# One block of two layers: the convolution stage's falls, likeness and matrix stores reordered

## The diff under test

VectorE joins both falls in one operation by head (the sums are kept negated, and the exponential gets the sign); GpSimd's subtraction goes. ScalarE copies the likeness from PSUM to SBUF, GpSimd masks it (two multiplies) ahead of its multiply by the steps, and the side bank is free with the copy. The falls start one tile later, the store of a finished matrix and the next ahead rows' load are issued before the back rows' load, ScalarE does the exponential and the back falls at the head of its tile, and VectorE adds the back shares at the end of the same tile.

```diff
--- before.py
+++ after.py
@@ -1267,7 +1267,7 @@
         self.early.close()
 
 
-MIX_FIRST = 5
+MIX_FIRST = 6
 MIX_ROWS = 4
 MIX_UNITS = LT * SSD_G
 HG = SSD_H // SSD_G
@@ -1299,9 +1299,11 @@
         back_rows, shares = sb("back_rows", [P, HG, P]), sb("shares", [P, 2, HG, P])
         fall = work[:, 2:4, :].rearrange("p a (b h l) -> p (a b) h l", h=HG, l=P)
         alike = work[:, 1, 4 * CTX:4 * CTX + 4 * P].rearrange("p (b d l) -> p b d l", d=2, l=P)
+        plain = work[:, 1, 4 * CTX + 4 * P:4 * CTX + 6 * P].rearrange("p (b l) -> p b l", l=P)
         cum = a[:, :, :].rearrange("p t h -> p (t h)").rearrange("p (m h) -> p m h", h=SSD_H)
         rows_loaded = [sem(f"rows_loaded{b}") for b in range(MIX_ROWS)]
-        back_loaded, ahead_fallen, back_fallen, fallen, decayed = (sem(x) for x in ("back_loaded", "ahead_fallen", "back_fallen", "fallen", "decayed"))
+        back_loaded, back_fallen, fallen, decayed = (sem(x) for x in ("back_loaded", "back_fallen", "fallen", "decayed"))
+        alike_taken = sem("alike_taken")
         alike_ready, alike_masked, ahead_shared, shared, mixed = (sem(x) for x in ("alike_ready", "alike_masked", "ahead_shared", "shared", "mixed"))
         mix_stored = [sem(f"mix_stored{b}") for b in range(2)]
         block = ctx.enter_context(nc.Block(no_gpsimd_drain=True))
@@ -1343,12 +1345,14 @@
                 sp.dma_start(back_rows[:, :, :].rearrange("p h l -> p (h l)"), rows_of_unit(1, u)).then_inc(back_loaded, 16)
 
             def keep_mix(u):
-                if u + 3 < MIX_UNITS:
-                    load_back(u + 3)
                 sp.wait_ge(mixed, u + 1)
                 sp.dma_start(mix_rows[u], shares[:, u % 2].rearrange("p h l -> p (h l)")).then_inc(mix_stored[u % 2], 16)
                 if u + MIX_ROWS < MIX_UNITS:
                     load_rows(u + MIX_ROWS)
+                if u == 1:
+                    load_back(4)
+                elif 3 <= u < MIX_UNITS - 2:
+                    load_back(u + 2)
 
             for c in range(CONV_SLOTS, CONV_CHUNKS):
                 done = CONV_CHUNK * (c - CONV_SLOTS + 1)
@@ -1362,8 +1366,8 @@
                         load_rows(u)
                     load_back(0)
                     load_back(1)
-                if c == CONV_SLOTS + 2:
-                    load_back(2)
+                if CONV_SLOTS + 2 <= c <= CONV_SLOTS + 3:
+                    load_back(c - CONV_SLOTS)
                 if c > CONV_SLOTS + 2:
                     for u in range(2 * (c - CONV_SLOTS - 3), 2 * (c - CONV_SLOTS - 2)):
                         keep_mix(u)
@@ -1374,14 +1378,16 @@
 
         @block.gpsimd
         def _(pool):
-            def fall_together(u):
-                pool.wait_ge(ahead_fallen, u + 1)
-                pool.wait_ge(back_fallen, u + 1)
-                pool.tensor_tensor(fall[:, u % MIX_ROWS], fall[:, u % MIX_ROWS], back_rows[:, :, :], ALU.subtract).then_inc(fallen, 1)
+            def mask_alike(u):
+                pool.wait_ge(alike_taken, u + 1)
+                if u >= 2:
+                    pool.wait_ge(shared, u - 1)
+                for d, name in enumerate(("upto", "from")):
+                    pool.tensor_tensor(alike[:, u % 2, d], plain[:, u % 2], k.const(name), ALU.mult).then_inc(alike_masked, 1)
 
             def share_ahead(u):
                 c, g = u // SSD_G, u % SSD_G
-                pool.wait_ge(alike_masked, u + 1)
+                pool.wait_ge(alike_masked, 2 * (u + 1))
                 if u >= 2:
                     pool.wait_ge(mix_stored[u % 2], 16 * (u // 2))
                 pool.tensor_tensor(shares[:, u % 2], alike[:, u % 2, 0].unsqueeze(1).to_broadcast([P, HG, P]),
@@ -1395,9 +1401,8 @@
             for i in range(N_TILES):
                 for u in alike_at(i - 1):
                     mix(u)
-                for u in falls_at(i):
-                    fall_together(u)
                 for u in alike_at(i):
+                    mask_alike(u)
                     share_ahead(u)
 
         @block.tensor
@@ -1450,7 +1455,7 @@
                     if i >= R + 2:
                         pe.wait_ge(side_taken, i - R - 1)
                     if alike_at(i - 1):
-                        pe.wait_ge(alike_masked, alike_at(i - 1)[-1] + 1)
+                        pe.wait_ge(alike_taken, alike_at(i - 1)[-1] + 1)
                     for j in range(KD):
                         last = pe.matmul(side[:, i % 2, 0:CTX], w[:, j, m * P:(m + 1) * P], hcT[:, j, :], start=(j == 0), stop=(j == KD - 1))
                     last.then_inc(side_ready, 1)
@@ -1488,7 +1493,10 @@
                 b = vec[:, V_CONVB + tile:V_CONVB + tile + 1]
                 act.wait_ge(main_taken, i + 1)
                 act.activation(convolved(i), convolved(i), ACT.Silu, bias=b).then_inc(silued, 1)
+
+            def silu_c(i):
                 if i >= R:
+                    b = vec[:, V_CONVB + CONV_TILES[i]:V_CONVB + CONV_TILES[i] + 1]
                     act.wait_ge(side_taken, i - R + 1)
                     act.activation(xcw[:, i % 4, :], xcw[:, i % 4, :], ACT.Silu, bias=b).then_inc(silued_c, 1)
 
@@ -1513,7 +1521,7 @@
                 act.activation(dec[:, :, 32 * i:32 * i + 32], sums[i][:, 0:2 * N_SEG * 32].rearrange("p (m h) -> p m h", h=32), ACT.Exp).then_inc(exp_out, 1)
             for d, bank in enumerate((prod, side[:, 1, :])):
                 act.wait_ge(rows_summed, d + 1)
-                act.activation(cumT[:, d, :], bank[0:32, :], ACT.Copy).then_inc(rows_taken, 1)
+                act.activation(cumT[:, d, :], bank[0:32, :], ACT.Copy, scale=-1.0).then_inc(rows_taken, 1)
             act.activation(a[:, :, :].rearrange("p t h -> p (t h)"), sums[0][:, 0:2 * N_SEG * 32], ACT.Copy).then_inc(exp_out, 1)
             act.wait_ge(exp_out, 7)
             act.sem_inc(decays_ready, 1)
@@ -1523,22 +1531,31 @@
                 c, g = u // SSD_G, u % SSD_G
                 act.wait_ge(back_loaded, 16 * (u + 1))
                 for h in range(HG):
-                    ins = act.activation(back_rows[:, h, :], back_rows[:, h, :], ACT.Relu, scale=-1.0,
+                    ins = act.activation(back_rows[:, h, :], back_rows[:, h, :], ACT.Relu,
                                          bias=cum[:, N_SEG + c, g * HG + h:g * HG + h + 1])
                 ins.then_inc(back_fallen, 1)
 
             def decay(u):
                 act.wait_ge(fallen, u + 1)
-                act.activation(fall[:, u % MIX_ROWS], fall[:, u % MIX_ROWS], ACT.Exp).then_inc(decayed, 1)
+                act.activation(fall[:, u % MIX_ROWS], fall[:, u % MIX_ROWS], ACT.Exp, scale=-1.0).then_inc(decayed, 1)
+
+            def take_alike(i, n, v):
+                act.wait_ge(alike_ready, alike_at(i)[-1] + 1)
+                if v >= 2:
+                    act.wait_ge(alike_masked, 2 * (v - 1))
+                act.activation(plain[:, v % 2], side[:, (i + 1) % 2, n * P:(n + 1) * P], ACT.Copy).then_inc(alike_taken, 1)
 
             for i in range(N_TILES):
+                for v in falls_at(i - 1):
+                    decay(v)
+                for v in falls_at(i):
+                    back_falls(v)
                 silu(i)
+                for n_at, v in enumerate(alike_at(i)):
+                    take_alike(i, n_at, v)
+                silu_c(i)
                 if i > R:
                     take(i - 1)
-                for v in falls_at(i):
-                    back_falls(v)
-                for v in falls_at(i - 1):
-                    decay(v)
             take(N_TILES - 1)
             act.wait_ge(flip_taken, 2 * (N_TILES - R))
 
@@ -1590,21 +1607,14 @@
             link(dve.tensor_tensor(dt[:, :, :].rearrange("p t h -> p (t h)"), ln, pos, ALU.add))
             link(dve.tensor_tensor(a[:, :, :], dt[:, :, :], a_log[:, :].unsqueeze(1).to_broadcast([P, N_SEG, 64]), ALU.mult))
             dve.tensor_scalar(a[:, :, :], a[:, :, :], -1.0, None, ALU.mult).then_inc(a_ready, 1)
-            def ahead_falls(u):
+            def falls(u):
                 c, g = u // SSD_G, u % SSD_G
                 dve.wait_ge(rows_loaded[u % MIX_ROWS], 16 * (u // MIX_ROWS + 1))
+                dve.wait_ge(back_fallen, u + 1)
                 for h in range(HG):
-                    ins = dve.tensor_scalar(fall[:, u % MIX_ROWS, h, :], fall[:, u % MIX_ROWS, h, :], cum[:, c, g * HG + h:g * HG + h + 1], 0.0,
-                                            ALU.subtract, ALU.min)
-                ins.then_inc(ahead_fallen, 1)
-
-            def mask_alike(i, at_col, u):
-                dve.wait_ge(alike_ready, alike_at(i)[-1] + 1)
-                if u >= 2:
-                    dve.wait_ge(shared, u - 1)
-                for d, name in enumerate(("upto", "from")):
-                    ins = dve.tensor_tensor(alike[:, u % 2, d], side[:, (i + 1) % 2, at_col:at_col + P], k.const(name), ALU.mult)
-                ins.then_inc(alike_masked, 1)
+                    ins = dve.scalar_tensor_tensor(fall[:, u % MIX_ROWS, h, :], fall[:, u % MIX_ROWS, h, :], cum[:, c, g * HG + h:g * HG + h + 1],
```

(10 more changed lines are left out.)

## The program it belongs to

```python
xbc = silu(conv5(h @ w_in[:, xbc_columns]) + b)     # x | B | C
alike = B[c, g] @ C[c, g].T                         # 128 x 128, by group
fall = min(s_ahead[l] - s_ahead[m], 0) - max(s_back[m] - s_back[l], 0)
share = upto * alike * dt_ahead[m] + from_ * alike * dt_back[m]
mix[c, h] = share * exp(fall)                       # used by the scan that follows
```

## Baseline

| | |
|---|---|
| median of 3 (lowest, highest) | 3357.23 us (3356.68, 3359.36) |
| profiled execution, its span | 3363.13 us, 3361.3 us |
| granted clock of TensorE, mean | 0.948 |
| TensorE / VectorE / ScalarE / GpSimd busy, of the span | 89 / 37 / 17 / 14% |
| the stage's main products, first and last start | 546.4, 833.2 us |

### Its profile

How to read it: one execution, slowest core, us unless ns; L and a number is a source line. 1 busy time by engine, 2 the same in 40 slices (tenths; PEclk the granted TensorE clock), 3 DMA queues, 4 the chain that set the end, 5 groups by cost and what they waited for, 6 DMA issues and landing times. The chain is left out here.

```text
span 3361.3 us, 38535 instructions
## 1 busy us (share of the span) xinstructions
PE 2984.4 (89%) x15902; PEld 1684.8 (50%) x15902; DVE 1257.9 (37%) x2477; ACT 557.5 (17%) x1091; POOL 461.4 (14%) x326
## 2 busy tenths in 40 slices
PE   6997999988999998989999999987978789996995
PEld 5444775555545776534443443434437753544332
DVE  2235844688645444101101101114365553513113
ACT  2001711455012001000000000002023212301111
POOL 0005030254722330000000000001002200002001
PEclk9998999999999998999999999998989899997998
DMA  7722021342312124699999999995110130054996
GB/s 261 257 92 73 2 80 53 123 155 97 113 63 100 50 101 201 272 429 427 428 428 427 427 428 428 428 427 213 38 38 3 36 109 26 26 225 160 425 424 266
DMA packets 141429, 702.30 MB, mean 209 GB/s; under 512 B 18667, under 2 KB 46990, under 8 KB 108233
## 3 DMA queue, kind: packets, MB, share of 16 engines
q1 hardware_dynamic: 124601, 663.80, 49.3%
q10 hardware_dynamic: 11616, 27.92, 2.2%
q0 software_dynamic: 5040, 8.13, 0.7%
HBM read 697.32 MB, written 22.68 MB: 214 GB/s over the span
## 5 line engine op out<-in xcount | busy, mean ns | idle before, releaser
L2353 PE MATMUL ec_wide<-ec_ring,ec_xg 128*64 128x512 f32 x2048 | 456.2, 600 | 19.7 <-issue 15.5
L2353 PEld LDWEIGHTS ec_wide<-ec_ring,ec_xg 128*64 128x64 f32 x2048 | 147.2, 138 | 308.4 <-issue 304.2
L2387 PE MATMUL ec_acc<-ec_ring,ec_hidT 128*64 128x512 f32 x1024 | 232.0, 608 | 30.7 <-DMA ec_ring<-in_w_exp_down 29.9
L2512 DVE TENSOR_SCALAR ec_xg<-ec_piece,ordered 128x128 f32<-128x128 f32 x64 | 21.9, 405 | 567.5 <-PE ec_piece L2401 567.5
L2387 PEld LDWEIGHTS ec_acc<-ec_ring,ec_hidT 128*64 128x64 f32 x1024 | 81.6, 140 | 178.2 <-issue 178.0
L622 POOL TENSOR_TENSOR rkv_sums<-h2mT 128x1024 f32<-128x1024 f32 x2 | 7.0, 3522 | 1000.4 <-DMA uT<-in_x 1000.4
L2401 PEld LDWEIGHTS ec_piece<-ec_sel,x 128*128 128x128 f32 x512 | 122.9, 336 | 8.6 <-issue 5.7
L2401 PE MATMUL ec_piece<-ec_sel,x 128*128 128x128 f32 x512 | 124.4, 406 | 2.8 <-DVE ec_sel L2494 2.8
L4053 PE MATMUL hm_gu<-hm_ring,hm_xg 128*64 128x512 f32 x432 | 115.9, 605 | 5.4 <-DMA hm_ring<-in_moe_w_gu 2.8
L2476 ACT ACTIVATE ec_hidT<-ec_acc 128x512 f32<-128x512 f32 x32 | 17.4, 594 | 518.8 <-PE ec_acc L2376 518.8
L1445 PE MATMUL conv_main<-hT,conv_early 128*128 128x512 f32 x192 | 86.2, 604 | 2.9 <-DVE bcT L1555 2.9
(11 more groups left out here) (795 smaller groups left out, 5392.2 us busy)
## 6 DMA issues: line engine op xcount, KB each, us to landing
ec_ring<-in_w_exp_gate SPq DMA_DIRECT2D x64, 2048.0 KB, 18.0
ec_ring<-in_w_exp_up SPq DMA_DIRECT2D x64, 2048.0 KB, 27.0
ec_ring<-in_w_exp_down SPq DMA_DIRECT2D x64, 2048.0 KB, 19.6
hm_ring<-in_moe_w_gu SPq DMA_DIRECT2D x27, 2048.0 KB, 25.5
hm_ring<-in_moe_w_down SPq DMA_DIRECT2D x11, 2048.0 KB, 28.2
ahead_qkv<-in_w_in SPq DMA_DIRECT2D x10, 2048.0 KB, 9.6
hm_ring_late<-in_moe_w_down SPq DMA_DIRECT2D x5, 2048.0 KB, 24.8
u2T<-in_moe_w_gu SPq DMA_DIRECT2D x5, 2048.0 KB, 22.9
```

The lines of the kernel that those rows point to most:

```text
L2353: last = pe.matmul(wide[half(e), b, :], xg[:, u % 2, j, half(e)], w[e][:, a, b * 512:(b + 1) * 512], start=(j == 0), stop=(j == KD - 1))
L2387: last = pe.matmul(acc[half(e), h, :], hidT[:, f, half(e)], w[e][:, r, h * 512:(h + 1) * 512], start=(f == 0), stop=(f == FT - 1))
L2512: last = dve.tensor_scalar(xg[:, u % 2, j, :], piece[:, m % 2, i * P:(i + 1) * P], scale_cols[:, j:j + 1], shift_cols[:, j:j + 1], ALU.mul ...
```

## On the chip

About level: a run takes 0.26% less time than it did.

The change gives 3350.42 us (median of 17 runs, 3348.96 to 3354.23) against 3359.36 us for the kernel before in the 17 runs taken beside it: ratio 0.9974, interval 0.9967 to 0.998, 8.9 us less. Forecast were 3332 us and a range from 3324 to 3347. The profiled execution took 3349.48 us, its span is 3347.6 us.

What follows compares the result with a forecast made beforehand. TensorE was taken to set the stage's pace, standing still 26.2 us; those waits plus about 4 of half-speed stretch, less about 4 for double units and loop, took 3357.2 to 3331, named 3332 us, range 3324 to 3347.

Steps and rivals of the forecast that it cites:

- forecast gain of 26: Whole kernel: net about 26 us off 3357.2, from 26.2 of waits plus about 4, less about 4 coming back.
- the likeness' masking: TensorE's side products wait 26.2 us (11 waits) for VectorE's masking in the same bank; ScalarE's copy should free it.
- VectorE's work per tile: Steady tile: filters 3.85 and 2.52, back shares 2.19, joined falls about 2.2; 10.8 us, under TensorE's 11.44.
- joined falls about 2.2 by that operation's price: VectorE's joined falls in a tile: about 2.2 us, priced like the back shares at 2.19.
- TensorE's own tile: Steady part: a tile starts every 13.08 us, TensorE waits 1.64 of them, so its own work is about 11.44.
- The loop through the back rows' load: Falls, back rows' load, ScalarE, masks, shares, filters: 23.1 us over two tiles, 11.55 per tile, hardly over TensorE's 11.44.
- the long wait at the double units: First two tiles: double units still hold up VectorE, but most of TensorE's 10.6 us wait should go.
- about 4 had been put back for these units and the loop together: Deduction from the gain: about 4 us come back for the double units and the two-tile loop.
- the stretch at half speed behind the long wait: TensorE's side products behind the long wait, 6.60 against 3.69 us: about 4 us gained.
- Nothing behind the stage takes the gain back: Later stages: the net gain of about 26 us reaches the kernel's time, 3331, with 3332 named for loss at the ends.
- The rival, slower through late back rows: Back rows land in 8 us instead of 4.5, the loop takes 27 us, 13.5 a tile: 3363 us; slower 0.05.

## Afterwards

### Why the prediction was wrong

**The main cause.** The change took away the wait it aims at, but it put VectorE's new operation, the joined falls, at the time at which GpSimd multiplies by the ahead steps, and VectorE's operation stands still while GpSimd's runs. The joined falls have two inputs in SBUF; each of GpSimd's 16 multiplies of 1.90 us held one of them (the longest took 2052 ns, the median 343), so that in a steady tile the eight of one unit took 4.20 us instead of 2.18. VectorE then had 12.48 us of uninterrupted work a tile, and set the pace in TensorE's place: 13.08 us a tile became 12.48, where TensorE alone needs 11.20. TensorE's waits at the side products went from 26.2 us to 14.0 and not to near none, and the kernel took 3350.4 us, 8.9 less than before, where 3332 was forecast.

**What the runs show.** With GpSimd's multiply cut to one head of eight (its result is then not complete), the longest fall took 555 ns, and the kernel 3331.6 us, 30.1 below the one before. With all the work kept, but GpSimd's operations moved beside VectorE's filters, the eight falls took 2.18 us, the tile 11.20, and the kernel 3339.4 us, 22.3 below. With GpSimd's multiply merely waiting for the falls, these took 2.18 us too, VectorE stood idle 2.07 us instead, and the kernel took 3357.5 us, 4.1 below. Shown is thus that the falls are dear only beside GpSimd.

How much the overlap costs is read from the starts of TensorE's main products in the traces. Tiles 10 to 12 come right behind the two tiles that have two units of mixing matrices each (double units); tiles 13 to 22 are the steady part, with one unit each or none:

| kernel | tiles 10 to 12, us | tiles 13 to 22, us |
|---|---|---|
| before | 47.3 (649.69 to 696.99) | 129.8 (to 826.78) |
| changed | 40.3 (646.23 to 686.49) | 123.4 (to 809.90) |
| changed, multiply waits for the falls | 45.0 (647.65 to 692.60) | 125.2 (to 817.75) |
| changed, same work kept apart | 43.6 (646.03 to 689.67) | 111.8 (to 801.44) |
| changed, multiply cut to one head | 35.0 (647.13 to 682.10) | 111.8 (to 793.86) |

In the ten steady tiles the change gained 6.4 us, and 18.0 with the work kept apart, as much as with the multiply cut. These 11.6 us are most of the 17 that were missing from the forecast gain of 26. The rest lies behind the double units, where keeping the work apart was no help (43.6 against 40.3) and only the shorter multiply was.

That the two operations exclude each other agrees with the Trainium skill, page "SBUF — State Buffer", section "Who interferes with whom": a VectorE instruction with two SBUF inputs contends with a GpSimd instruction that reads SBUF, and the loser is blocked for the whole instruction. By that rule the filters, with one input in PSUM, are free, and the trace agrees: 3.10 us beside a GpSimd multiply and without one. On the blocking, the trace agrees where VectorE was held (one fall of 2051 ns over a multiply of 1.90 us). Where GpSimd was held, it waited for a whole run of VectorE operations and not for one: a multiply of 2.36 us took 4.23. What decides which of the two is held is not shown: in a steady tile of the changed kernel the fall started at 744.47 us and the multiply at 744.48 by their records, and it was the fall that stood.

**The steps of the prediction, one by one.**

- TensorE stood still 26.2 us for the likeness' masking, and freeing the bank by a ScalarE copy would take this away. Right in mechanism: with the overlap cut short, these waits fell to 1.1 us, and the stage, from like points, from 236.0 to 205.6 us. In the changed kernel 14.0 us of waits were left. The bank was to be free long before the side products; with VectorE at 12.48 us a tile the copy ended only 0.15 us before they started (755.94, 756.09). With the work kept apart it ended 1.8 us before (750.76, 752.54).
- VectorE's work per tile is 10.8 us, "joined falls about 2.2 by that operation's price". This step failed. The price came from back shares that ran while GpSimd waited for them. Measured: 4.20, and the sum 12.48, over TensorE's 11.20.
- TensorE's own tile is 11.44 us. It was 11.20: 13.08 less the wait of 1.64 still holds 0.24 that go with the wait. Undisturbed side products start 0.16 us before the main products' recorded end, and take 3.62 us where those behind a wait take 3.69. A small term, on the favourable side.
- The loop through the back rows' load takes 23.1 us for two tiles, 11.55 a tile. This did no harm: ScalarE stood 42.4 us before back rows in all, yet the falls' inputs were ready 2.1 us early, and in two of the experiments tiles followed at 11.2 us or less. The load took a median of 3.7 us in the changed kernel and 4.4 with the work kept apart, where 4.5 was put.
- Most of the long wait at the double units goes. It did: 10.56 us became 3.50. But tiles 10 to 12 still took 40.3 us against 35.0 with the multiply cut, 5.3 more, where about 4 had been put back for these units and the loop together, and with the work kept apart TensorE waited 6.3 us there.
- About 4 us come back with the stretch at half speed behind the long wait. Right in direction: in the kernel before, TensorE's granted clock fell to 0.50 (1.2 GHz) at 670.7 us, in the wait of 10.56 us, and rose at 684.4; in the changed kernel it was 0.50 from 667.5 to 670.9. It was worth less than 4: from the start of the side products behind the long wait to the next main products 7.31 us passed (678.48 to 685.79), where 4.33 is undisturbed, so 3.0.
- Nothing behind the stage takes the gain back. It held: the stage gave 12.2 us in the traces and the kernel 8.9 in the medians, which is within what single executions differ by. With the multiply cut, with the work kept apart and with the multiply waiting, the stage gave 30.4, 21.7 and 4.3 us, and the kernel 30.1, 22.3 and 4.1.
- The rival, slower through late back rows, did not happen. What did happen was not among the risks named: VectorE and GpSimd meet in every steady tile, which they had not done before.

**Where it could have been read.** The trace before had the collision in the two double units. In each, one back share took 1.97 us, against a median of 346 ns, and GpSimd's mixing multiply took 4.23 us where it takes 2.36 elsewhere:

```profile
L1613 DVE SCALAR_TENSOR_TENSOR conv_shares<-y,dt,conv_shares x128: 336/346/1968, 649.2 to 830.5; 128x128 f32<-128x128 f32 x128
```

```profile
670.10 3.75 POOL L1387 TENSOR_TENSOR conv_shares<-y,dt 128x1024 f32<-128x1024 f32 x2
672.03 5.90 DVE L1613 SCALAR_TENSOR_TENSOR conv_shares<-y,dt,conv_shares 128x128 f32<-128x128 f32 x16 [4.05 <-POOL conv_shares L1387]
675.91 4.23 POOL L1393 TENSOR_TENSOR conv_shares<-conv_shares,y 128x1024 f32<-128x1024 f32 x1 [2.06 <-DVE conv_shares L1613]
```

Sixteen back shares took 5.90 us there, not twice 2.19: the first met GpSimd's second multiply. GpSimd's mixing started among the last eight and ended 2.2 us after the last of them (677.93, 680.14), so it waited for the run and then took about its own length. Right behind, the first of the eight old ahead falls was held too, though it has one tensor input in SBUF and not two: it took 1826 ns where the median is 281, and ended with GpSimd's second mixing:

```profile
680.10 2.35 POOL L1393 TENSOR_TENSOR conv_shares<-conv_shares,y 128x1024 f32<-128x1024 f32 x1
...
680.71 1.83 DVE L1597 TENSOR_SCALAR y<-y,a 128x128 f32<-128x128 f32 x1
```

In the steady tiles of that kernel GpSimd's three operations all lay beside filters and masks, which read PSUM, or beside VectorE's own waits, which is why VectorE's prices looked clean.

### What to carry to other kernels

When an operation that reads its tensors from SBUF is given to VectorE, or moved, draw GpSimd's operations beside it first: the price of the operation alone holds only beside an idle GpSimd, and an overlap can cost nearly the length of the GpSimd operation. This is shown here for two SBUF inputs beside each of 16 multiplies, and for one SBUF input once. Put GpSimd's work beside VectorE operations that read PSUM; here that order alone, with the same work, turned 8.9 us below the kernel before into 22.3. In a trace, a minimum and a median that agree, with a maximum several times as long (335, 343 and 2052 ns here), point to such a hold; a group's mean hides it.

### What the runs showed of the hardware

- VectorE is held for a whole GpSimd operation: a fall of 0.34 us took 2.05 beside a GpSimd multiply of 1.90, and a GpSimd operation of 0.40 to 0.45 us made the longest fall 555 ns.
- GpSimd can be held for a whole run of VectorE operations: its multiply of 2.36 us took 4.23 when it started among back shares that followed each other without a gap.
- A GpSimd multiply that holds a fall costs GpSimd nothing itself in the steady tiles: 1.90 us with and without falls beside it. The two short masks took 0.90 us beside falls and 0.78 beside filters.
- VectorE operations with an input in PSUM were not held: the four filter operations took 3.10 us with and without GpSimd beside them.
- Fewer instructions on one engine did not shorten its day: VectorE's count went down by 32 (2477 to 2445), its busy time up by 27.2 us (1257.9 to 1285.1). The profile counts a hold as busy time: the falls are 65.7 us busy in the changed kernel and 35.2 where GpSimd's multiply waits for them.
